# Recurrence branch: where the 32 products of the next tile's r and g stand in the order of TensorE

**Trace summary.** One profiled execution on the slowest core, in us unless ns is written; L12 is line 12 of the kernel. 1 busy time (PEld: TensorE's weight loads), 2 busy tenths in 40 slices (PEclk: granted clock), 3 DMA queues, 4 the chain that ended last, 5 costly groups with the idle time before them and its releaser, 6 DMA issues. The chain is left out here.

```text
span 3700.5 us, 67905 instructions
## 1 busy us (share of the span) xinstructions
PE 3609.8 (98%) x29984; PEld 2714.1 (73%) x29984; DVE 1563.1 (42%) x3085; ACT 718.5 (19%) x1677; POOL 188.7 (5%) x265
## 2 busy tenths in 40 slices
PE   6999999999999999999999999999999999999998
PEld 3589646557787666778658675677777687999998
DVE  3323355553432422222000633555555554666565
ACT  2101243320002223112000311222222221000000
POOL 0000000000000000000000000222222211000000
PEclk9999999999999999999999999999999999999999
DMA  9443322333444433465533233111111122444443
GB/s 402 183 181 137 114 91 98 115 116 150 188 159 146 168 121 137 156 243 176 194 136 137 69 137 103 38 38 49 49 49 49 47 70 91 164 170 172 171 171 115
DMA packets 73509, 490.02 MB, mean 132 GB/s; under 512 B 8448, under 2 KB 10496, under 8 KB 19456
## 3 DMA queue, kind: packets, MB, share of 16 engines
q1 hardware_dynamic: 70848, 466.65, 34.3%
q0 software_dynamic: 2368, 19.02, 1.4%
HBM read 481.44 MB, written 4.19 MB: 131 GB/s over the span
## 5 line engine op out<-in xcount | busy, mean ns | idle before, releaser
L1172 PE MATMUL ps<-h,w 128*128 128x256 f32 (+1 forms) x2496 | 844.4, 480 | 5.9 <-ACT h L1867 5.3
L1172 PEld LDWEIGHTS ps<-h,w 128*128 128x128 f32 x2496 | 455.8, 191 | 251.2 <-issue 220.1
L1280 PE MATMUL ps<-h,w 128*128 128x256 f32 (+1 forms) x1024 | 374.8, 500 | 1.3 <-issue 1.3
L1280 PEld LDWEIGHTS ps<-h,w 128*128 128x128 f32 x1024 | 180.7, 189 | 89.0 <-issue 69.3
L1449 PE MATMUL ps<-zone 64*64 64x64 f32 x4608 | 178.3, 220 | 5.0 <-issue 4.5
L1592 PE MATMUL ps<-h,zone 128*128 128x128 f32 (+1 forms) x1296 | 173.4, 287 | 0.8 <-DVE y L2825 0.8
L2371 DVE TENSOR_REDUCE modc<-ps 128x4 f32<-128x16 f32 x72 | 12.4, 172 | 379.4 <-PE ps L1120 378.9
L1166 PE MATMUL ps<-w,h 128*128 128x256 f32 x768 | 168.5, 380 | 0.0
L1449 PEld LDWEIGHTS ps<-zone 64*64 64x64 f32 x4608 | 161.4, 135 | 8.3 <-issue 6.3
L1592 PEld LDWEIGHTS ps<-h,zone 128*128 128x128 f32 x1296 | 161.6, 192 | 5.8 <-issue 1.2
L1037 POOL TENSOR_TENSOR zone<-zone 128x256 f32<-128x256 f32 x160 | 130.3, 827 | 670.8 <-ACT zone L2012 502.3
(11 more groups left out here) (461 smaller groups left out, 5290.6 us busy)
## 6 DMA issues: line engine op xcount, KB each, us to landing
w<-in_wm SPq DMA_DIRECT2D x128, 1024.0 KB, 6.8
w<-in_w SPq DMA_DIRECT2D x48, 1024.0 KB, 5.0
w<-in_we SPq DMA_DIRECT2D x34, 1024.0 KB, 5.2
w<-in_wi SPq DMA_DIRECT2D x34, 1024.0 KB, 5.0
w<-in_wrw SPq DMA_DIRECT2D x32, 1024.0 KB, 5.0
w<-in_wo SPq DMA_DIRECT2D x24, 1024.0 KB, 5.2
x_context<-in_wmg SPq DMA_DIRECT2D x24, 1024.0 KB, 6.0
w<-in_wbr SPq DMA_DIRECT2D x48, 512.0 KB, 4.5
```

The lines of the kernel that those rows point to most:

```text
L1172: last = mm(pass_psum(s, q), rows[:, n * P:(n + 1) * P], src[k], start=(k == 0), stop=(k == s.kt - 1))
L1280: last = mm(ps[:, m, 0:T - NC * n], halves.rows(k)[:, m * P:(m + 1) * P], h[:, k, NC * n:T], start=(k == 0), stop=(k == KT - 1))
```

**Timings so far.**

| what | before |
|---|---|
| profiled execution | 3702.26 us |
| its span | 3700.5 us |
| TensorE matmul busy | 3609.8 us (98%) |
| TensorE weight load busy | 2714.1 us (73%) |
| VectorE busy | 1563.1 us (42%) |
| ScalarE busy | 718.5 us (19%) |
| mean granted TensorE clock | 0.995 |

**Task.**

```python
def step(S, inp):
    rt, vt, wt, kt, at, bt = inp
    sa = jnp.einsum('bhij,bhj->bhi', S, at)
    S = S * wt[:, :, None, :] + sa[..., None] * bt[:, :, None, :] + vt[..., None] * kt[:, :, None, :]
    return S, jnp.einsum('bhij,bhj->bhi', S, rt)
...
r, k, v = (z + m * (centred_neighbour_mean(z) - z) for z, m in ((r0, mu[0]), (k0, mu[1]), (v0, mu[2])))
...
b_rw = y_rw.astype(dt) * jax.nn.silu(keep(rw_gate))
```

**Change tried.** Before, 24 of the 32 products of r and g are handed out six at a time after the first four transpositions, and the last eight after the fifth, ahead of the first round. Now three are handed out after each of the first four transpositions, none after the fifth, and one in each of the twenty rounds, between the round's first group of small products and the second group of the round before. In the last tile the tanh and the gating of the late panel follow the rounds.

```diff
                 for q in range(1, 5):
-                    run(passes, 6)
+                    run(passes, 3)
                     pe.wait_ge(s_tre, 5 * it + q)
                     rw_transpose(it, q)
                     if q == 2 and it >= 1:
                         rw_variance(it - 1)
-                run(passes)
                 pe.wait_ge(s_tre, 5 * it + 5)
                 for n in range(21):
                     if n < 20:
...
                         last.then_inc(s_pp, 1)
                         beside(n)
+                        run(passes, 1)
                     if n >= 1:
...
                 transposed(4)
-                if it == 7:
-                    late_tanh(2)
                 for n in range(20):
...
                 if it < 7:
                     rw_raw(it + 1, 3)
                     rw_norm_square(it + 1)
+                else:
+                    late_tanh(2)
...
-                if it == 7:
-                    late_gate(2)
                 for n in range(20):
                     update(n)
...
+                if it == 7:
+                    late_gate(2)
```

**After the run.** Change in run time: +1.3%.

The changed kernel takes 3750.8 us (median of four runs, 3748.8 to 3751.4) against 3702.0 us, 1.0129 times as long (95% interval 1.0117 to 1.0142); the medians are 48.8 us apart. The profiled execution has a span of 3749.7 us.

A forecast was written before the change was run, and what follows sets the result against it. The prediction took TensorE to bound the kernel both ahead of the rounds and in them, so moved products cancel; 3702 us + 9 us idle ahead of the rounds + 32 us for passing between sizes = 3743 us, range 3714 to 3772.

The forecast's parts named there:

- the rounds have no hole for a product: In the rounds VectorE waits 0.71 us of 1.40 us for TensorE, so the 8.2 us of moved products cost the same there.
- The way to a faster kernel: Rounds wait partly for copies and additions, so a product costs half its 0.41 us: about 3680 us; chance of faster 0.08.
- The passage between sizes: In each of 20 rounds, small products to a full-size one and back: 0.20 us, 4.0 us a tile, 32 us in all.
- 3760 us or more: Case in which leaving the wide product in a round costs something too, beside the way in.
- The idle time ahead of the first round: TensorE idles about 1.3 us before the first round, behind ScalarE's table load and root; seven tiles, 9 us.
- three products cover a copy: In the first gaps, three products and the transposition take 1.78 us, the copy is done after 1.45 us: gaps stay filled.
- The prediction's 41 us: Its additions to 3702 us: 9 us idle ahead of the rounds and 32 us for passing between product sizes.

**Why the prediction was right, and where its sum was off.**

The forecast was 3743 us (3714 to 3772), slower; measured were 3750.8 us against 3702.0 us, 48.8 us more.

**Main cause.** TensorE bounds the rounds of the chunk inverse, and the change makes it pass 20 times a tile from products of 64x64 to one of 128x128 and back. Each passage costs 0.36 us in a plain round, 0.37 us on average, beside the product's own 0.41 us: 59 us in eight tiles (46.07 us of rounds a tile, less 30.4 us of rounds that no stop disturbs and 8.3 us of products, times eight). With the same twenty products in five groups the kernel took 3722.6 us, in ten groups 3726.9 us, and with all of them ahead of the rounds 3703.5 us; a full-size product of only eight columns, put into each round of the kernel before, cost 59.8 us. The Trainium skill, "TensorEngine Tiling (Array Packing)", section "Key Properties", says that changing the tiling mode drains TensorE. The runs agree in so far as every change of size costs time, 0.14 us on the way in and 0.22 us on the way out; they don't show what TensorE does in that time, a drain or something else.

**That the rounds have no hole for a product** was the central step, and it held. Before, VectorE works 0.69 us and waits 0.71 us for TensorE in a round of 1.40 us, so it is TensorE that sets the pace. Of the 32 products of a tile 20 were moved, 66 us in eight tiles. They came out of the stretch ahead of the rounds and went into the rounds at full price. The way to a faster kernel that the prediction named, that short waits for copies and additions hide under the tails of small products and half of each product is free, did not happen: the round grew by 0.77 us, more than the product's 0.41 us.

**The passage between sizes** was the right mechanism, but mis-sized: 0.20 us a round, 32 us in all, from the way in alone, as read where a wide product follows small ones in `rw_recur`. In the rounds the way in costs 0.14 us. The way out, which the prediction held possible ("3760 us or more") but left out of its sum, costs 0.22 us: 0.36 us in a full round, 59 us in all. The rows ahead of a wide product show one half of a passage; the other half is the start of what comes after it, and the kernel before has such places: 16 records of wide products loaded from 2628.57 should end their 3.31 us at 2631.88, and the first small one is loaded at 2632.23, 0.35 us later.

**The idle time ahead of the first round** was expected at 1.3 us in seven tiles, 9 us, since the fifth copy stands behind a table load (1.28 us) and a root (0.42 us) on ScalarE. The trace has 1.40 us there, of which 0.33 us were there before the change, and the stage ahead of the rounds shrank by 58.7 us in eight tiles where 66.1 us of products were taken away (160 x 0.413 us): 7.4 us lost. That held within 2 us. So did the step that three products cover a copy: with three in each gap and the other twenty ahead of the rounds the kernel took 3703.5 us, not to be told from before.

**What the sum lacked** was a gain. In the kernel before, TensorE stops in single rounds, mostly with no engine named that it waits for; these stops cost about 17.5 us in all (with the slower clock after one of them), and after the change there are none. A row of the kernel before, weight loads in its timeline:

```profile
2639.00 0.66 PEld L1449 LDWEIGHTS ps<-zone 64*64 64x64 f32 x20 [0.81 <-issue]
```

and the last tile of the kernel before, stretches by time (from:to; length; busy us and instructions of PE, PEld, DVE, ACT, POOL; granted clock; busy share of the DMA engines; GB/s):

```profile
3060.00:3068.00 8.00, 8.00 (x271) 7.93 (x269) 3.91 (x7) 2.25 (x6) 3.08 (x4) 1.00 0.49 171
3068.00:3071.20 3.20, 0.59 (x21) 0.45 (x16) 0.55 (x2) 0.38 (x1) 0.00 (x0) 0.89 0.59 241
3071.20:3076.00 4.80, 4.71 (x61) 4.47 (x62) 0.84 (x2) 0.66 (x2) 4.00 (x2) 0.50 0.02 3
```

Here TensorE stands nearly still for 3.2 us ahead of the last of the twenty rounds, and then works 4.8 us at a granted clock of 0.50, the lower level of 1.2 GHz. After the change that tile's rounds run at 1.00 without a stop; their end:

```profile
3110.00:3125.00 15.00, 14.44 (x314) 11.53 (x312) 5.29 (x10) 4.41 (x10) 0.00 (x0) 1.00 0.13 29
```

The stops cost least where the rounds are stretched by a full-size product each (none after the change, 2.8 us with the tiny product), little with ten groups (1.4 us), and more with five (8.3 us). The profile names no releaser for them, but its DMA records point to one:

```profile
q8 instruction: 238, 3.90, 0.4%
```

This queue of the kernel before brings instructions, 238 transfers of 16,384 bytes. Over TensorE's 59,968 records (29,984 loads and as many matmuls) that is 65 bytes a record, so by its size it is TensorE's. One transfer is then worth some 250 records, an estimate: 3.7 us of small products at a load with its matmul every 0.029 us. In the middle of the rounds the transfers start 3.5 to 4.3 us apart. The twelve longest stops (0.40 to 2.93 us from one weight load's start to the next) all end 1.21 to 1.51 us after such a transfer has landed, and the five longest of these (0.95 us and more) are those where the queue had paused, with 6.9 to 20.2 us between the starts of that transfer and the one before it. With five groups the four longest (0.55 to 2.45 us) end 1.38 to 1.59 us after one. They aren't random either: with all twenty products ahead of the rounds, so that the rounds are those of before, the two longest stops (3.10 and 1.95 us) stand in the same rounds of the same tiles as before the change (2.93 and 1.95 us). So in dense small products TensorE most likely waits for its own instructions, and the wide products with their passages (a load and its matmul every 0.043 us, 50 loads in 2.17 us) give the queue time. This is read from the times of the records; no run changed the supply of instructions alone.

The account is then closed, in the traces as in the times: 66 us of products moved, which cancel; 7.4 us idle ahead of the rounds; 59 us of passages; less 17.5 us of stops that vanished: 48.8 us. The prediction's 41 us came within 8 us of it partly by luck: its passages were 27 us too small, and the gain of 17.5 us that it didn't see made up for most of that.

**What to carry to other kernels.**

Before cutting a run of wide products into single ones to spread them between small ones, look whether the engines around wait for TensorE: then there is no hole, and each cut adds a passage between sizes, 0.36 us here, nearly the price of the product. If wide work must stand among small products, put it there in few groups, and keep it where it already covers a wait (here a copy behind a table load). Price a passage by starts on both sides, and take a named releaser as a hint only: moving the product by one place showed that the copy named here was not waited for. Where TensorE stops without a releaser, compare the end of the stop with the landings of its instruction queue.

**What the runs showed of the hardware.**

A full-size product of eight columns between products of 64x64 cost 0.46 us of period, with its own two records in it. A change between two groups of 64x64 products costs nothing visible: a round of the kernel before with 32 further small records takes 2.25 us (first load of L1435 at 2645.18 and again at 2647.43), 0.85 us more than the 1.40 us of a plain round, and 32 records at the rounds' pitch of 0.029 us are 0.93 us. And a slower stream of products can have fewer stops: about 17.5 us of them at a period of 1.40 us, none at 2.17 us.
